# Four modulation vectors as products on the token partitions, with three quarters of the last one loaded after the expert gathers

## The chip, the cores and the metric
The kernel runs on the 8 cores of one Trainium2 chip. Each core owns 64 of the 512 tokens and works without talking to the others; every core reads all the weights. The metric is the device time of the slowest core in microseconds (us), as the median of several runs.

## The reference, cut to what matters
One layer of a diffusion backbone, all in float32, 1024 features. Six modulation vectors come from one product of the conditioning vector, and each token passes two sub-layers:

```python
sh1x, sc1x, gt1x, sh2x, sc2x, gt2x = jnp.split(
    (jax.nn.silu(c) @ w_mod[l] + b_mod[l])[:, None, :], N_MOD, axis=-1)
hx = modulate(rms_norm(x, g_pre1[l]), sh1x, sc1x)        # h * (1 + scale) + shift
...                                                      # v, q, kv, u, gates, attention
y = merge(o_a, o_b, zx[..., OFF_GA:OFF_GB], zx[..., OFF_GB:], w_pa[l], w_pb[l], w_o[l])
x = x + gt1x * rms_norm(y, g_post1[l])
hx2 = modulate(rms_norm(x, g_pre2[l]), sh2x, sc2x)
x = x + gt2x * rms_norm(peer(hx2, w_pq[l], k1[l], k2[l], u_exp[l], v_exp[l]), g_post2[l])
```

`w_mod` has 6 x 1024 columns, so each of the six vectors costs a 4 MB weight. `peer` scores product keys, picks 16 experts for each of 8 heads and each token, dots the token with each expert's u row, and sums the v rows with those weights.

## The kernel before, in words
Weights pass through a ring of 1 MB pieces (`raw`, 12 slots, and three borrowed slots of `uv`). SyncE (SP) issues the loads in the order `LOADS` (line 314); before a piece goes into a used slot, SP waits for the count of pieces that TensorE (PE) has used (`piece_used`), and nothing behind a waiting load is issued. PE uses the pieces in its own written order. No scheduler is at work: every engine's order is the code's.

A modulation chunk (`mod0` to `mod11`, 512 columns, two pieces each) is a product with `silu_c` as 32 columns of weights, four k-tiles side by side in the array (`half`, line 385). ScalarE (ACT) copies the sum to `stk`, four small products turn it to features on partitions (`turn`, line 441), VectorE (DVE) adds the bias (line 934). For the scale, gate and shift of the second half of the layer, and the last gate, the vector is needed again with features along the free axis: DVE multiplies it into eight diagonal blocks (`diag_vec`, line 1066), and two products with ones (`spread`, line 432) spread it over the token rows.

The wide projections (`u`, `ga`, `gb`, `pa`, `pb`, `o`: four pieces each, `wide`, line 405) put the tokens' first 512 columns on partitions 0 to 63 and the last 512 on 64 to 127. In the stretch around the change PE runs: `ga`, values, `mod8`, attention values, `gb`, `mod9`, `pa`, `mod4`, `mod5`, `pb`, `mod6`, `mod7`, the merge `m`, `o`. Then two norms on ACT and DVE (lines 858 to 1108) with tiny sums on PE (`norm_sums`, line 663), the turn of `h2` (line 424), `pq0`, its scores, and DVE's choice of the first 16 experts. Only then does GpSimd (POOL) issue gathers (line 362): 64 slots, each a 1 MB row gather of u and v, through a ring of 8. The last slot is split into a u half and a v half.

For each slot DVE dots (line 1176), ACT applies gelu (line 910), DVE builds a scaled diagonal (line 1183) and PE adds the v rows (line 710), which frees the slot. `pq2`, `pq3` and the remaining choices run between the slots. At the end: squares of the sum (line 918), a sum over rows (line 715), a root (line 747), the last DVE step (line 1208) and two 128 KB stores from SP and ACT.

## Time and profile before

| what | value |
|---|---|
| median of 3 runs | 429.41 us (428.94 to 453.13) |
| profiled execution, its own time | 429.57 us |
| span of the profiled core (core 3, the slowest) | 427.4 us |
| spans of the 8 cores | 423.2 to 427.4 us |
| PE, DVE, ACT, POOL busy | 318.2, 185.1, 83.2, 88.7 us |
| DMA | 138.81 MB, mean 325 GB/s |

The profiled execution is 2.2 us longer than its span. The busy shares say which engine works most over all; the kernel has two stages with different limits, so the shares of a stage are read from a table by stretches, and the order of events from timelines. Where a row of PE says "idle before", the releaser behind it names what ended that idle time. The last row of each stage tells more than the shares: the first gather, the last gather's dot, and the store.

### The profile page before, as it was taken

Reading aid. Unit: us, or ns where it says so; the run is one execution under the profiler, and the core shown is the slowest. Engines: PE = TensorE matmul, PEld = TensorE weight load, DVE = VectorE, ACT = ScalarE, POOL = GpSimd, SP = SyncE. Lnnn points to the kernel's source line nnn. Section 1 sums busy time; section 2 is a strip of 40 time slices with the busy share of each in tenths; the row PEclk is TensorE's granted clock in tenths of the full one; section 3 lists DMA queues with packets and bytes.
Section 4 is the critical chain, followed back from the end, with each engine's and each line's share of the span. In section 5 each row is a group of like instructions: output and inputs, shape, how many; then the busy total and the mean of one; then the engine's idle time right before and its main releaser. Section 6 shows DMA issues by size and latency. Waiting matters only on the chain.

```text
span 427.4 us, 3664 instructions; the slowest of 8 cores (423.2 to 427.4 us)
## 1 busy us (share of the span) xinstructions
PE 318.2 (74%) x1294; PEld 122.0 (29%) x1294; DVE 185.1 (43%) x449; ACT 83.2 (19%) x191; POOL 88.7 (21%) x79
## 2 busy tenths in 40 slices
...
PEclk9999999999999999697955966585655565555566
DMA  8999999999999999999999999999999999999991
GB/s 205 326 342 347 309 353 338 332 333 349 344 317 351 340 344 329 340 345 350 314 321 324 343 330 346 343 344 334 337 305 331 340 341 343 343 340 344 340 307 29
DMA packets 20420, 138.81 MB, mean 325 GB/s; under 512 B 2545, under 2 KB 2993, under 8 KB 4274
## 3 DMA queue, kind: packets, MB, share of 16 engines
...
q8 instruction: 10, 0.16, 0.1%
q14 instruction: 8, 0.07, 0.1%
HBM read 138.31 MB, written 0.26 MB: 324 GB/s over the span
## 4 chain that ended last, share of the span: by engine, by line
PE 45%; DMA 40%; DVE 6%; issue 4%; ACT 2%; POOL 1%; SPq 0%; DVEq 0%; ACTq 0%; POOLq 0%
DMA uv<-in_experts,idx 37%; PE PS L385 11%; PE PS L405 10%; PE PS L462 4%; PE PS L710 4%; DMA raw<-in_mod 3%; PE PS L441 3%; PE PS L577 2%; PE PS L576 2%; POOL uv L362 1%; PE PS L616 1%; DVE wkv L293 1%; PE PS L432 1%; PE PS L506 1%; DVE uv L1176 1%
## 5 line engine op out<-in xcount | busy, mean ns | idle before, releaser
L710 PE MATMUL PS<-uv,diag 128*64 128x512 f32 x256 | 112.9, 982 | 76.2 <-DVE diag L1183 76.2
L362 POOL DMA_INDIRECT uv<-in_experts,idx x63 | 80.0, 1269 | 290.2 <-DVE idx L1156 184.2
L1176 DVE SCALAR_TENSOR_TENSOR uv<-uv,h2n 128x1024 f32<-128x1024 f32 x64 | 78.4, 1225 | 82.3 <-DMA uv<-in_experts,idx 81.8
L710 PEld LDWEIGHTS PS<-uv,diag 128*64 128x64 f32 x256 | 18.0, 189 | 162.3 <-DVE diag L1183 147.8
L910 ACT ACTIVATE dots<-dots 128x1 f32<-128x1 f32 x64 | 13.0, 203 | 176.3 <-DVE uv L1176 176.3
L385 PE MATMUL PS<-raw,silu_c 128*32 128x512 f32 x184 | 26.5, 680 | 11.5 <-DMA raw<-in_mod 11.5
L934 DVE TENSOR_TENSOR modT<-PS,vecs 128x8 f32<-128x8 f32 x12 | 2.0, 166 | 64.5 <-PE PS L441 64.5
L462 PE MATMUL PS<-wkv,xT_all 128*128 128x192 f32 x96 | 19.3, 364 | 3.2 <-DVE wkv L293 3.2
L385 PE MATMUL PS<-raw,h2T 128*64 128x512 f32 x64 | 20.2, 785 | 0.8 <-ACTq L744 0.8
L1183 DVE TENSOR_SCALAR diag<-stacked_i,dots,gate_w 128x64 f32<-128x64 f32 x64 | 19.9, 311 | 1.1 <-ACT dots L910 1.1
L462 PEld LDWEIGHTS PS<-wkv,xT_all 128*128 128x128 f32 x96 | 18.1, 216 | 6.5 <-DMA xT_all<-in_xT_all 4.8
L730 ACT COPY stk<-PS 128x512 f32<-128x512 f32 x16 | 9.4, 585 | 50.0 <-PE PS L385 50.0
L405 PE MATMUL PS<-raw,hT 128*64 128x512 f32 x80 | 18.4, 597 | 0.0
L441 PEld LDWEIGHTS PS<-pick,stk 128*128 128x128 f32 x96 | 13.9, 222 | 13.1 <-ACT stk L730 7.3
L441 PE MATMUL PS<-pick,stk 128*128 128x2 f32 x96 | 14.8, 276 | 2.1 <-ACT stk L730 2.1
L1026 DVE TENSOR_REDUCE top_s<-PS 128x1 f32<-128x768 f32 x4 | 3.8, 957 | 17.8 <-PE PS L577 17.8
L957 DVE TENSOR_REDUCE ssum<-sq 128x128 f32<-128x1024 f32 x6 | 11.3, 1931 | 0.4 <-ACT sq L761 0.4
L385 PEld LDWEIGHTS PS<-raw,silu_c 128*32 128x32 f32 x184 | 4.6, 114 | 23.1 <-issue 19.7
L385 PE MATMUL PS<-raw,hT 128*128 128x512 f32 x24 | 11.1, 605 | 0.0
L385 PEld LDWEIGHTS PS<-raw,h2T 128*64 128x64 f32 x64 | 5.9, 185 | 14.8 <-issue 13.5
L405 PE MATMUL PS<-raw,mT 128*64 128x512 f32 x32 | 9.1, 732 | 0.0
L405 PEld LDWEIGHTS PS<-raw,hT 128*64 128x64 f32 x80 | 5.4, 136 | 9.9 <-issue 9.8
...
## 6 DMA issues: line engine op xcount, KB each, us to landing
raw<-in_mod SPq DMA_DIRECT2D x23, 1024.0 KB, 23.5
raw<-in_pq SPq DMA_DIRECT2D x8, 1024.0 KB, 31.9
raw<-in_ga SPq DMA_DIRECT2D x4, 1024.0 KB, 24.3
raw<-in_o SPq DMA_DIRECT2D x4, 1024.0 KB, 26.6
xT_all<-in_xT_all SPq DMA_DIRECT2D x3, 1024.0 KB, 24.9
raw<-in_v SPq DMA_DIRECT2D x3, 1024.0 KB, 18.7
raw<-in_u SPq DMA_DIRECT2D x3, 1024.0 KB, 18.8
raw<-in_gb SPq DMA_DIRECT2D x3, 1024.0 KB, 28.9
```

The lines of the kernel that those rows point to most:

```text
L362: nc.gpsimd.indirect_dma_start(out=uv[:, n % N_UV, :], out_offset=None, in_=inp["experts"], in_offset=bass.IndirectOffsetOnAxis(ap=idx[:, ...
L385: last = nc.tensor.matmul(stack_bank(c)[rows, :], columns[:, k, 0:width], w[:, k - h * HALF, :], start=k < groups, stop=k >= KD - groups)
L405: last = nc.tensor.matmul(half_rows(h, b), tokens[:, k, 0:OWN], w[:, k % 2, h * CH:(h + 1) * CH], start=k == 0, stop=k == KD - 1)
L441: last = nc.tensor.matmul(turn_bank(c)[:, n * width:(n + 1) * width], stacked(c)[:, n * P:(n + 1) * P], adds, start=True, stop=True)
L462: last = nc.tensor.matmul(kv_bank(t // 2)[:, t % 2, :], xT_all[:, t // 2, k, t % 2 * P:(t % 2 + 1) * P], wkv[:, int(t >= NXT), k, :], star ...
L576: nc.tensor.matmul(PS[:, b + n, 0:k1 - k0], q, ckvT[:, k0:k1], start=True, stop=False)
L710: last = nc.tensor.matmul(half_rows(h, 6), diag[:, n % 8, :], uv[:, n % N_UV, D + h * CH:D + (h + 1) * CH], start=n == 0, stop=n == SLOTS - 1)
L730: nc.scalar.copy(stacked(c), stack_bank(c)).then_inc(stack_read[PROJ.index(c) % 2], 1)
L910: nc.scalar.activation(dots[:, n:n + 1], dots[:, n:n + 1], ACT.Gelu_apprx_tanh).then_inc(sem("acts_set"), 1)
L957: nc.vector.tensor_reduce(ssum[:, t * P:(t + 1) * P], sq[t % 2][:, :, :].rearrange("p k t -> p t k"), AX.X, ALU.add).then_inc(sem("ssum_se ...
L1176: nc.vector.scalar_tensor_tensor(out=u, in0=u, scalar=1.0, in1=h2n[:, :], op0=ALU.mult, op1=ALU.mult, accum_out=dots[:, n:n + 1]).then_inc ...
L1183: nc.vector.tensor_scalar(diag[:, n % 8, :], stacked_i[:, :], dots[:, n:n + 1], gate_w[:, n:n + 1], ALU.mult, ALU.mult).then_inc(sem("diag ...
```

## The change: what it does
`mod4` to `mod11` are gone as chunks of 512 columns with 32 columns of weights. Their weights are laid out as four 4 MB matrices `sc2`, `gt1`, `sh2` and `gt2` and multiplied by `silu_w`, in which all 64 token columns hold the same silu(c), so that each token row gets the vector at once. The biases come in through a product with `rows_in` (14 rows of 512) that starts the sum (`spread_rows`, line 432); the three norm gains are spread in the same way. The turns, the modulation copies on ACT, the bias additions and `diag_vec` go for these vectors. `o` stands between the first and second half of `sh2`, and the last two quarters of `sh2` follow the two norm sums. The last quarter of `gt2` is cut in two: of its five pieces one is loaded ahead of `pq2` and used at slot 38, the other four (1, 1, 0.5 and 0.5 MB) are loaded after SP has waited for slot 62's gather, and used after everything else on PE. The last gather is one whole gather again.

```diff
-GT2_AT, NAT_AT, GATE_AT = 9, 38, 44
...
+GATE_AT = 38
...
+ROW_OF = {"sc2": 0, "gt1": 2, "sh2": 4, "gt2": 6, "g_pre2": 8, "g_post1": 10, "g_post2": 12}
+ROWS = 14
...
+ORDER = ["mod2", "mod3", "mod0", "mod1", "latent", "v0", "uq", "uk", "v1", "u", "ga", "sc2", "gb", "pa", "gt1", "pb", "sh2", "o", "pq0", "pq1", "pq2", "pq3", "gt2"]
...
+WIDE = ("u", "ga", "gb", "pa", "pb", "o", "sc2", "gt1", "sh2")
+parts = lambda c: 1 if c in ("uk", "uv") else 4 if c in WIDE else 5 if c == "gt2" else 2
+pieces = lambda *chunks: [(c, h) for c in chunks for h in range(parts(c))]
+late = [("gt2", h) for h in range(1, 5)]
...
+USED = pieces(*ORDER[:ORDER.index("sh2")]) + pieces("sh2")[0:2] + pieces("o") + pieces("sh2")[2:4] + pieces("pq0", "pq1", "pq2", "pq3", "gt2")
...
+LOADS = pieces("mod2", "mod3", "latent", "mod0", "mod1", "uq", "uk", "v0") + [p for p in USED[PIECE_AT["v1", 0]:] if p not in late and p != ("gt2", 0)]
+LOADS.insert(LOADS.index(("pq2", 0)), ("gt2", 0))
+LOADS += late
...
+                if (c, h) == late[0]:
+                    sp.wait_ge(uv_in[(SLOTS - 2) % N_UV], 16 * ((SLOTS - 2) // N_UV + 1))
...
+                src = inp[c][h] if c != "gt2" or h < 3 else inp[c][3][:, (h - 3) * D:(h - 2) * D]
...
-                if n < SLOTS - 1:
-                    nc.gpsimd.indirect_dma_start(out=uv[:, n % N_UV, :], out_offset=None, in_=inp["experts"],
-                                                 in_offset=bass.IndirectOffsetOnAxis(ap=idx[:, n:n + 1], axis=0)).then_inc(uv_in[n % N_UV], 16)
...
-            pool.wait_ge(sem("idx_last_set"), 2)
...
+                nc.gpsimd.indirect_dma_start(out=uv[:, n % N_UV, :], out_offset=None, in_=inp["experts"],
+                                             in_offset=bass.IndirectOffsetOnAxis(ap=idx[:, n:n + 1], axis=0)).then_inc(uv_in[n % N_UV], 16)
...
+                        if c in ROW_OF:
+                            spread_rows(c, b, stop=False)
...
+                    ks = range(2 * q, 2 * q + 2) if c != "gt2" or q < 3 else [q + 3]
+                    for k in ks:
                         for h in range(2):
-                            last = nc.tensor.matmul(half_rows(h, b), tokens[:, k, 0:OWN], w[:, k % 2, h * CH:(h + 1) * CH], start=k == 0, stop=k == KD - 1)
...
+            def spread_rows(c, b, stop):
+                for h in range(2):
+                    last = nc.tensor.matmul(half_rows(h, b), ident[0:ROWS, ROW_OF[c] + h:ROW_OF[c] + h + 1].to_broadcast([ROWS, OWN]), rows_in[:, :], start=True, stop=stop)
+                return last
...
-                pe.wait_ge(sem("vec_set"), SPREADS.index(c) + 1)
                 turn_free(c)
-                for h in range(2):
-                    last = nc.tensor.matmul(half_rows(h, 2 + TURNS.index(c) % 2), ones[:, 0:OWN], diag_vec[:, 4 * h:4 * h + 4, :].rearrange("p k f -> p (k f)"), start=True, stop=True)
-                last.then_inc(turned, 1)
+                spread_rows(c, 2 + TURNS.index(c) % 2, stop=True).then_inc(turned, 1)
...
+            spread("g_pre2")
...
-            half("mod8", 0, silu_c, COLS)
+            wide("sc2", (0, 1), silu_w)
             turn_nat("u", u_nat, "u_set")
-            half("mod8", 1, silu_c, COLS)
+            wide("sc2", (2, 3), silu_w)
...
-            turn("mod8")
+            spread("g_post1")
...
-            mod("mod9")
             pe.wait_ge(sem("oa_set"), 1)
             wide("pa", (0, 1), uT)
-            turn("mod9")
             pe.wait_ge(sem("own_set"), 1)
             turn_free("x")
             for k in range(KD):
                 last = nc.tensor.matmul(half_rows(k // HALF, 2 + TURNS.index("x") % 2)[:, k % HALF * P:(k % HALF + 1) * P], xT_own[:, k, :], ident[:, :], start=True, stop=True)
             last.then_inc(turned, 1)
             wide("pa", (2, 3), uT)
-            mod("mod4")
-            half("mod5", 0, silu_c, COLS)
-            turn("mod4")
-            spread("a2")
-            half("mod5", 1, silu_c, COLS)
+            wide("gt1", (0, 1), silu_w)
+            spread("g_post2")
+            wide("gt1", (2, 3), silu_w)
             pe.wait_ge(sem("ob_set"), 1)
-            wide("pb", (0, 1), obT)
-            turn("mod5")
-            wide("pb", (2, 3), obT)
-            mod("mod6")
-            half("mod7", 0, silu_c, COLS)
-            turn("mod6")
-            spread("gt1")
-            half("mod7", 1, silu_c, COLS)
-            turn("mod7")
+            wide("pb", range(4), obT)
+            wide("sh2", (0,), silu_w)
             turn_nat("m", gb_nat, "m_set")
-            spread("sh2")
+            wide("sh2", (1,), silu_w)
             pe.wait_ge(sem("mT_set"), 1)
             wide("o", range(4), mT)
...
             norm_sums(0)
+            wide("sh2", (2,), silu_w)
             norm_sums(1)
+            wide("sh2", (3,), silu_w)
...
-            mod("mod10")
             scored(1)
-            mod("mod11", between="mod10")
-            turn("mod11")
...
-                if n == NAT_AT:
-                    spread("gt2")
+                if n == GATE_AT:
+                    wide("gt2", (0,), silu_w)
...
+            wide("gt2", range(1, 5), silu_w)
...
+            proj_done(dve, "sh2")
+            chain(nc.vector.scalar_tensor_tensor(out=h2_nat[:, :], in0=spare[:, :], scalar=st(S_NR + 1), in1=stack_bank("sh2"), op0=ALU.mult, op1=ALU.add))
...
-            dve.wait_ge(sem("nat_set"), 1)
-            dve.wait_ge(sem("y_squared"), 1)
-            chain(nc.vector.tensor_tensor(y_out[:, :], bank(6), gt2_nat[:, :], ALU.mult))
             dve.wait_ge(sem("y_root"), 1)
+            dve.wait_ge(sem("g2_copied"), 1)
             chain(nc.vector.reciprocal(st(S_YR), st(S_YR)))
-            nc.vector.scalar_tensor_tensor(out=y_out[:, :], in0=y_out[:, :], scalar=st(S_YR), in1=x1_nat[:, :], op0=ALU.mult, op1=ALU.add).then_inc(sem("out_done"), 1)
+            chain(nc.vector.scalar_tensor_tensor(out=z[:, :], in0=bank(6), scalar=st(S_YR), in1=g2_nat[:, :], op0=ALU.mult, op1=ALU.mult))
+            proj_done(dve, "gt2")
+            chain(nc.vector.tensor_tensor(z[:, :], stack_bank("gt2"), z[:, :], ALU.mult))
+            nc.vector.tensor_tensor(y_out[:, :], z[:, :], x1_nat[:, :], ALU.add).then_inc(sem("out_done"), 1)
```

PE from the product that was `mod6` to the first scores, before (a name like `mT` or `silu_c` is the tokens' side, `raw` and `uv` the weights' slots, `gb_nat` the merged gates):

```order
L385 MATMUL PS<-raw,silu_c 32x512 x12
L441 MATMUL PS<-pick,stk 128x2 x4
L432 MATMUL PS<-diag_vec,ones 64x512 x2
L385 MATMUL PS<-uv,silu_c 32x512 x4
L441 MATMUL PS<-pick,stk 128x2 x4
L424 MATMUL PS<-ident,gb_nat 128x128 x4
L432 MATMUL PS<-diag_vec,ones 64x512 x2
L405 MATMUL PS<-raw,mT 64x512 x16
L663 MATMUL PS<-stat,stacked_i 64x1 x4
L424 MATMUL PS<-ident,h_nat 128x128 x4
L385 MATMUL PS<-raw,h2T 64x512 x8
```

and now, the same place, with `silu_all` as silu of the conditioning and `rows_in` as the bias rows:

```order
L432 MATMUL PS<-rows_in,ident 64x512 x2
L407 MATMUL PS<-raw,silu_all 64x512 x4
L426 MATMUL PS<-ident,gb_nat 128x128 x4
L407 MATMUL PS<-raw,silu_all 64x512 x4
L407 MATMUL PS<-raw,mT 64x512 x4
L407 MATMUL PS<-uv,mT 64x512 x4
L407 MATMUL PS<-raw,mT 64x512 x8
L659 MATMUL PS<-stat,stacked_i 64x1 x2
L407 MATMUL PS<-raw,silu_all 64x512 x4
L659 MATMUL PS<-stat,stacked_i 64x1 x2
L407 MATMUL PS<-raw,silu_all 64x512 x4
L426 MATMUL PS<-ident,h_nat 128x128 x4
```

The turns and spreads between are gone, `o` starts after two quarters of `sh2`, and the other two quarters stand behind the two norm sums, the last of them ahead of the turn of `h_nat`.

SP's loads over the same stretch to the end, before:

```order
L314 DMA raw<-in_mod 128x2048 x3
L314 DMA uv<-in_mod 128x2048
L314 DMA raw<-in_o 128x2048 x4
L314 DMA raw<-in_pq 128x2048 x4
L314 DMA raw<-in_mod 128x2048 x4
L314 DMA raw<-in_pq 128x2048 x4
```

and now (`sh`, `gt` are `sh2`, `gt2`):

```order
L319 DMA raw<-in_sh 128x2048 x2
L319 DMA raw<-in_o 128x2048
L319 DMA uv<-in_o 128x2048
L319 DMA raw<-in_o 128x2048 x2
L319 DMA raw<-in_sh 128x2048 x2
L319 DMA raw<-in_pq 128x2048 x4
L319 DMA raw<-in_gt 128x2048
L319 DMA raw<-in_pq 128x2048 x4
L319 DMA raw<-in_gt 128x2048 x2
L319 DMA raw<-in_gt 128x1024 x2
```

Four loads of `gt` now stand behind all of `pq`, and only there is the wait for slot 62.

PE at the end of the program, before:

```order
L675 MATMUL PS<-kT,turn_q 128x128 x2
L710 MATMUL PS<-uv,diag 64x512 x30
L432 MATMUL PS<-diag_vec,ones 64x512 x2
L710 MATMUL PS<-uv,diag 64x512 x52
L715 MATMUL PS<-stat,stacked_i 64x1 x2
```

and now:

```order
L432 MATMUL PS<-rows_in,ident 64x512 x2
L407 MATMUL PS<-raw,silu_all 64x512 x4
L703 MATMUL PS<-uv,diag 64x512 x52
L708 MATMUL PS<-stat,stacked_i 64x1 x2
L407 MATMUL PS<-raw,silu_all 64x512 x12
```

Twelve products of `gt2` now stand behind the last sum over rows; one quarter stands among the slots.

## Rows read from the trace of the kernel before
**Rows 1.** The page's slices: TensorE's granted clock and the DMA share, in tenths.
```profile
PEclk9999999999999999697955966585655565555566
DMA  8999999999999999999999999999999999999991
```

**Rows 2.** SP's timeline, start and length in us, of loads of pq0, pq1, then pq2, pq3.
```profile
154.01 10.59 SPq L314 DMA_DIRECT2D raw<-in_pq  x4
...
180.47 7.71 SPq L314 DMA_DIRECT2D raw<-in_pq  x4
```

**Rows 3.** Landing of the first load of each of those two rows: last number, us after issue.
```profile
raw<-in_pq SPq DMA_DIRECT2D x1, 1024.0 KB, 31.2
...
raw<-in_pq SPq DMA_DIRECT2D x1, 1024.0 KB, 30.4
```

**Rows 4.** Timelines of POOL and DVE: first gather, first dot, dots of slots 62 and 63.
```profile
213.37 1.14 POOL L362 DMA_INDIRECT uv<-in_experts,idx  x1 [184.24 <-DVE idx L1156]
...
222.94 1.23 DVE L1176 SCALAR_TENSOR_TENSOR uv<-uv,h2n 128x1024 f32<-128x1024 f32 x1 [9.32 <-DMA uv<-in_experts,idx]
...
416.16 1.23 DVE L1176 SCALAR_TENSOR_TENSOR uv<-uv,h2n 128x1024 f32<-128x1024 f32 x1 [0.91 <-DMA uv<-in_experts,idx]
...
417.89 1.22 DVE L1176 SCALAR_TENSOR_TENSOR uv<-uv,h2n 128x1024 f32<-128x1024 f32 x1
```

**Rows 5.** One stretch by engines (PE, PEld, DVE, ACT, POOL), then granted clock, DMA share, GB/s.
```profile
416.00:417.00 1.00, 0.38 (x2) 0.00 (x0) 0.84 (x1) 0.00 (x0) 0.00 (x0) 1.00 0.25 102
```

**Rows 6.** Groups of PE instructions from 118.1 to 176.8 us: busy us, mean ns, idle before.
```profile
L385 PE MATMUL PS<-raw,silu_c 128*32 128x512 f32 x88 | 10.7, 599 | 0.0
L441 PE MATMUL PS<-pick,stk 128*128 128x2 f32 x48 | 6.3, 254 | 0.7 <-ACT stk L730 0.7
...
L432 PE MATMUL PS<-diag_vec,ones 128*64 128x512 f32 x12 | 4.1, 774 | 1.1 <-DVE diag_vec L1066 1.1
...
L405 PE MATMUL PS<-uv,hT 128*64 128x512 f32 x8 | 1.9, 605 | 2.7 <-ACTq L736 2.7
...
L385 PE MATMUL PS<-uv,silu_c 128*32 128x512 f32 x8 | 1.1, 604 | 0.0
```

**Rows 7.** PE's timeline: second half of pb, last spreads, o, norm sums, turn, pq0.
```profile
162.30 3.65 PE L405 MATMUL PS<-raw,obT 128*64 128x512 f32 x16
...
169.58 1.08 PE L432 MATMUL PS<-diag_vec,ones 128*64 128x512 f32 x4
...
175.04 1.97 PE L432 MATMUL PS<-diag_vec,ones 128*64 128x512 f32 x4 [1.13 <-DVE diag_vec L1066]
176.80 9.10 PE L405 MATMUL PS<-raw,mT 128*64 128x512 f32 x32
...
189.28 0.28 PE L663 MATMUL PS<-stat,stacked_i 128*64 128x1 f32 x4 [2.31 <-ACT squares_out L862]
190.98 0.97 PE L424 MATMUL PS<-ident,h_nat 128*128 128x128 f32 x4 [1.42 <-DVE h_nat L1108]
192.74 6.25 PE L385 MATMUL PS<-raw,h2T 128*64 128x512 f32 x16 [0.79 <-ACTq L744]
```

**Rows 8.** PE's timeline around pq3: products of one slot, then pq3.
```profile
274.68 1.98 PE L710 MATMUL PS<-uv,diag 128*64 128x512 f32 x4 [1.14 <-DVE diag L1183]
276.44 5.34 PE L385 MATMUL PS<-raw,h2T 128*64 128x512 f32 x16
```

**Rows 9.** Timeline of the end: last sum over rows, last DVE step, SP's store.
```profile
422.44 0.38 PE L715 MATMUL PS<-stat,stacked_i 128*64 128x1 f32 x4 [0.78 <-ACT y_sq L918]
...
423.43 0.75 DVE L1208 SCALAR_TENSOR_TENSOR y_out<-y_out,stat,x_nat 128x512 f32<-128x512 f32 x1
...
424.20 0.52 SPq L324 DMA_DIRECT2D out<-y_out  x1
```

**Rows 10.** Landing of that store: last number, us after issue.
```profile
out<-y_out SPq DMA_DIRECT2D x1, 128.0 KB, 2.4
```

**Rows 11.** PE's timeline at the kernel's start: the third loaded piece.
```profile
15.40 1.08 PE L385 MATMUL PS<-raw,silu_c 128*32 128x512 f32 x4 [1.01 <-DMA raw<-in_mod]
```

More of the change, by code:

```diff
@@ L72 @@
-WIDE = ("u", "ga", "gb", "pa", "pb", "o")
-parts = lambda c: 1 if c in ("uk", "uv") else 4 if c in WIDE else 2
-pieces = lambda chunks: [(c, h) for c in chunks for h in range(parts(c))]
-USED = pieces(ORDER)
+GATE_AT = 38
+C_BMOD, C_C, C_PRE1, C_GQ, C_GKV, C_SGU, C_END = 0, 16, 32, 40, 42, 43, 51
+ROW_OF = {"sc2": 0, "gt1": 2, "sh2": 4, "gt2": 6, "g_pre2": 8, "g_post1": 10, "g_post2": 12}
+ROWS = 14
+ORDER = ["mod2", "mod3", "mod0", "mod1", "latent", "v0", "uq", "uk", "v1", "u", "ga", "sc2", "gb", "pa", "gt1", "pb", "sh2", "o", "pq0", "pq1", "pq2", "pq3", "gt2"]
@@ L79 @@
+LOADS.insert(LOADS.index(("pq2", 0)), ("gt2", 0))
+LOADS += late
 PROJ = [c for c in ORDER if c not in ("latent", "uq", "uk")]
 STACKED = [c for c in PROJ if c[0:3] == "mod" or c[0:2] == "pq"]
-TURNS = ["mod2", "mod3", "mod0", "mod1", "u", "mod8", "mod9", "x", "mod4", "a2", "mod5", "mod6", "gt1", "mod7", "m", "sh2", "h2", "pq0", "pq1", "mod10", "mod11",
-         "pq2", "pq3", "gt2"]
-SPREADS = ["a2", "gt1", "sh2", "gt2"]
+TURNS = ["mod2", "mod3", "mod0", "mod1", "g_pre2", "u", "g_post1", "x", "g_post2", "m", "h2", "pq0", "pq1", "pq2", "pq3"]
@@ L86, in places @@
 def places():
     held, count, slot_of, load_of, before = {}, {}, {}, {}, {}
-    for n, (c, h) in enumerate(pieces(LOADS)):
+    for n, (c, h) in enumerate(LOADS):
         free = [*range(N_RAW)]
-        if n < pieces(LOADS).index(("pq0", 0)):
+        if n < LOADS.index(("pq0", 0)):
             free += [N_RAW + 5, N_RAW + 6]
-            if n >= pieces(LOADS).index(("u", 2)):
+            if n >= LOADS.index(("u", 2)):
                 free.append(N_RAW + 3)
@@ L222, in layer @@
         h2T = over("h2T", "sga", 0, [P, KD, OWN])
+        y_out = over("y_out", "sgb", 0, [P, CH])
+        y_sq = over("y_sq", "sga", 0, [P, CH])
         mT = over("mT", "uT", 0, [P, KD, OWN])
@@ L400, in wide @@
                         stack_free(c)
+                        if c in ROW_OF:
+                            spread_rows(c, b, stop=False)
                     piece_loaded(pe, c, q)
                     w = loaded(c, q).rearrange("p (k n) -> p k n", k=2)
-                    for k in range(2 * q, 2 * q + 2):
+                    ks = range(2 * q, 2 * q + 2) if c != "gt2" or q < 3 else [q + 3]
+                    for k in ks:
                         for h in range(2):
-                            last = nc.tensor.matmul(half_rows(h, b), tokens[:, k, 0:OWN], w[:, k % 2, h * CH:(h + 1) * CH], start=k == 0, stop=k == KD - 1)
+                            last = nc.tensor.matmul(half_rows(h, b), tokens[:, k, 0:OWN], w[:, k - ks[0], h * CH:(h + 1) * CH], start=k == 0 and c not in ROW_OF, stop=k == KD - 1)
                     last.then_inc(piece_used, 1)
@@ L1156, in choose @@
                     nc.vector.scalar_tensor_tensor(out=idx[:, mine], in0=chosen[:, 0, :], scalar=float(NK), in1=chosen[:, 1, :], op0=ALU.mult, op1=ALU.add).then_inc(sem("idx_set"), 1)
-                    if j == PAIRS - 1:
-                        last = slice(TOP - 1, TOP)
-                        chain(nc.vector.scalar_tensor_tensor(out=expert_last[:, :], in0=chosen[:, 0, last], scalar=float(NK), in1=chosen[:, 1, last], op0=ALU.mult, op1=ALU.add))
-                        for i in range(2):
-                            nc.vector.tensor_scalar(idx_last[:, i:i + 1], expert_last[:, :], 2.0, float(i), ALU.mult, ALU.add).then_inc(sem("idx_last_set"), 1)
                     dve.wait_ge(sem("soft_out"), j + 1)
```

103 lines of the change are left out of this document (31 added, 72 removed).

## The prediction
> **What bounds the kernel now.** I read the slices of the page first. The DMA share is nine tenths or more in every slice but the first and the last [rows 1]: transfers run without a gap from the start to about 416 us, so up to there time is bytes. Next, where loads end and gathers begin. The first load of pq0 is issued at 154.01 and lands 31.2 us later, at 185.2; the first of pq2 lands at 180.47 + 30.4 = 210.9 [rows 2, 3]. Between issue and landing lie some 30 us of queue, so SP's waits cost nothing. The first gather is issued at 213.37, while loads are still landing; its dot starts at 222.94 and that of slot 62 at 416.16 [rows 4]: 193.2 us for 62 slots, 3.12 us for each MB. DVE waits for every gather, and PE for DVE; neither sets the pace. Then the tail. At 416 to 417 DMA is down to 0.25 of its share [rows 5]: the last bytes are through. From slot 62's dot to the span's end at 427.4 pass 11.24 us: dot of slot 63 at 417.89, last sum over rows done at 422.8, last DVE step 423.43 + 0.75, store from 424.20, 3.2 us to the end [rows 4, 9].
>
> The second thing to read is what starts the gathers: PE's chain through o, the norms and pq0. There PE's clock is at half (1.2 of 2.4 GHz) for part of the slices from 171 and from 192 us, which show 6 and 7 tenths [rows 1].
>
> **The change: what it takes from the gathers' end.** The same weights are loaded, but 3 MB of them behind the gathers: 3 x 3.12 = 9.4 us earlier for slot 62's dot, if no gap opens between loads and gathers. The 28 KB of bias rows are nothing beside 138 MB.
>
> Where does the load part end? The after kernel's last load ahead of the gathers, the second of pq3, has the place in the row of loads that the first of pq2 has now (three pieces fewer ahead; the small ones are the same), so it lands at 210.9 too. The shortest transfer, the 128 KB store, lands 2.4 us after issue [rows 10], 0.4 of it data at 325 GB/s, so start and receipt take about 2.0; POOL adds 1.14 [rows 4]. A first gather issued at G opens a gap of G + 3.1 - 210.9 = G - 207.8.
>
> **PE up to o.** From 118.1 to the start of o at 176.8 the groups of the eight old half-vectors are 10.7 + 1.1 (products), 6.3 (turns), 4.1 (spreads), with 0.7 + 1.1 + 2.7 of waits [rows 6]: 26.7. Each record overlaps the next by 0.07 (162.30 + 3.65 against 165.88), about 1.0 over fifteen pieces: 25.7. The wait of 2.7 is that of gb for the bank of ga, read by ACT after the attention values; ACT now reads ga before them, under sc2. New are ten quarters at half of 3.58 (the x16 row at full clock [rows 7]), 17.9, and six spreads (three biases, three gains) at 1.01 (the 1.08 row [rows 7]), 6.1: 24.0. The wait for m's copy lies under the second quarter of sh2. So o starts 1.7 us earlier, at 175.1. It took 9.10 [rows 7], in the slice with 6 tenths [rows 1]; without the waits before it I take full clock, 7.2. Its end: 182.3 instead of 185.9. The pieces of o move up by 2 MB in the queue, so they are not what it waits for.
>
> **Norms.** PE has now the two last quarters of sh2 there. The first fits into the 2.31 us of idle time before the second norm sum; the second starts after that sum, 3.4 us behind o's end (189.28 - 185.9), and ends at 5.45, while h2's last step (0.75) started at 4.3 before, as its turn stands at 5.1. That step now starts at 5.5: +1.25 us. From the turn to pq0 go 1.4 us at full clock: pq0 starts at 182.3 + 6.3 + 1.4 = 190.0, after its landing (185.2, next piece 3.1 later). It took 6.25, mostly at half [rows 7]. In the 5 us before the turn PE had two sums of 0.28; now it works 4.1 of 6.3, so I take full clock, 3.6. At half it is 6.25, the other bound. pq0 ends at 193.6 against 199.0; the first gather follows at 213.37 - 5.4 = 208.0. Gap: 0.2. With pq0 at half, 3.2.
>
> **Among the slots.** One quarter of gt2 and its bias are 12 instructions at 0.49 (half of 1.97/2 [rows 8]), 5.9 us, about what pq3 takes (5.34), which opens no DMA gap now: nothing. gt2's turns and diagonal on DVE go, also hidden.
>
> **Tail.** Let T be slot 62's dot. SP is released then. The last gather is whole: its dot starts between T + 1.7 (as now) and T + 3.1; most bytes are through, so T + 2.2. The last row sum ends 4.93 later (422.82 - 417.89), T + 7.1. Then PE has 24 instructions. From a cold start 4 + 16 took 281.78 - 274.68 = 7.1 us [rows 8], and four more at 0.22 make 8.0; 4 + 32 around o took 10.86, less twelve at 0.22, 8.2 [rows 7]. I take 8.1: done at T + 15.2. All at full clock they take 5.4, all at half 11.8. The transfers end at 9.4 + 2.0 = T + 11.4 by the store's row; by the kernel's start, where the third MB was in 14.2 us after the first issue at 1.20 [rows 11], at T + 14.2. With 0.9 for the last k-tile neither passes T + 15.2. Then two DVE steps of 0.7 and 0.75 with their releases, 1.6, and 3.2 for the store: T + 20.0. Tail: +8.8.
>
> The clock row says that PE runs half, then full after some 5 us of dense work (o, pq3). The Trainium skill (TensorE: Matmul & The Clock Gate, section "HAM oscillation — how this bites in real kernels") says more: bursts that each wait for a DMA start cold every time. By that rule the four pieces would be at half throughout, 11.8 instead of 8.1; by the rows PE has a backlog of one or two pieces when it arrives, and works through. That is rival C.
>
> **Sum.** -9.4 + 0.2 + 8.8 = -0.4 on the profiled execution's 429.57 (0.16 above the median): 429.2. The two halves of the change cancel: the bytes leave the front and come back at the end, where PE works them off alone.
>
> **Rivals**
> - **A, forecast (50%)**: as summed, 429.2, by itself 427 to 432.
> - **B, warm tail (17%)**: PE enters at full clock, and the clock is granted in full at 416 to 417 [rows 5]. It then ends with the last landing, T + 12.9; tail +6.5: 426.9. Against it: the last sum over rows took 0.38 where the like sum at the norms took 0.28 [rows 7, 9], so PE was cold there.
> - **C, cold tail (12%)**: 11.8 for the products, tail +12.5: 432.9.
> - **D, pq0 stays at half (12%)**: gap 3.2: 432.2. For it: the slice from 192 shows 7 tenths, after the like idle time.
> - **E, the norms turn into a PE wait (6%)**, the slower side. If the clock falls before o's end, the quarters of sh2 cost 3.9 each and both stand before h2: the second sum at 5.3 instead of 3.6, h2's turn at 10.1 instead of 5.0, o 9.1 and pq0 6.25. First gather at 216.8, gap 9.0, and 429.57 - 9.4 + 9.0 + 8.8 = 438.0. It decides from a first gather later than 207.8 on, one for one.
> - **F, the change does not shorten the gathers (3%)**: their end stays (a limit that is not bytes), the tail comes on top: 438.4. Against it: the DMA share of 9 in every slice.
>
> **Numbers.** 2% of 429.4, about what a measurement of this kernel can tell from no change, is 8.6 us. Faster than 420.8 is in no case: it would need the tail at its shortest and no receipt, 2%. Slower than 438.0: half of E and F and what I have not seen, 5%. Within: 93%. The range that holds 8 in 10 takes A with B, D and most of C: 425.5 to 435.5.
>
> **What would show it.** In the changed profile: slot 62's dot near 407 (front right) or still near 416 (F); the first gather at 208, and the DMA share around 210 without a gap (D, E if later); `o` at 7.2 us and pq0 at 3.6 (else clock); the last 24 instructions about 8 us long, at half and then full, behind pieces that have landed; the store about 20 us after slot 62's dot. Wrong would be a PE idle in the tail behind the loads, a DMA gap before the gathers of more than 3 us, or h2's step waiting for PE longer than 2 us.

## The result
The changed kernel takes 433.53 us (median of 4, 432.69 to 434.34), the kernel before 429.41 on the same chip (median of 3): ratio 1.0098, 95% interval 1.0071 to 1.0124. It is 4.1 us slower, inside the range of 425.5 to 435.5, but the forecast of 429.2 said no change, and there is one. (Now and then a pair of cores runs slower, whatever the kernel; such executions, and such cores of a profile, are left out of every number below.)

The profiled execution took 433.42 us, its slowest core, core 7, a span of 431.6. The page's slices, as [rows 1], with GB/s as a third row:

```profile
PEclk9999999999999999999558585756555585655658
DMA  7999999999999999999599999999999999999992
GB/s 203 322 348 339 324 341 345 326 342 335 333 343 351 339 335 336 349 339 325 160 296 342 344 342 346 342 347 333 322 325 345 341 345 334 346 337 336 324 307 71
```

Two things are new. Before, DMA showed 9 in every slice between the first and the last; now the slice from 205 us shows 5, with 160 GB/s where its neighbours have 325 and 296. And the clock row is full to the 19th slice: the slices in front of the gathers that showed 6 and 7 tenths are gone.

PE's timeline through o, the norms and pq0 on core 7, which answers to [rows 7] (start, length, line, operation, idle before and its releaser):

```profile
175.66 1.89 PE L407 MATMUL PS<-raw,mT 128*64 128x512 f32 x8
177.38 1.89 PE L407 MATMUL PS<-uv,mT 128*64 128x512 f32 x8
179.09 3.60 PE L407 MATMUL PS<-raw,mT 128*64 128x512 f32 x16
...
183.62 1.92 PE L407 MATMUL PS<-raw,silu_all 128*64 128x512 f32 x8
...
186.21 1.92 PE L407 MATMUL PS<-raw,silu_all 128*64 128x512 f32 x8
...
189.21 0.65 PE L426 MATMUL PS<-ident,h_nat 128*128 128x128 f32 x4 [1.08 <-DVEq L1079]
...
190.66 3.65 PE L384 MATMUL PS<-raw,h2T 128*64 128x512 f32 x16 [0.80 <-ACTq L738]
```

o takes 7.0 us at full clock, a quarter of the shift stands behind each norm sum, and pq0 takes 3.65 where it took 6.25 on core 3 (5.7 in the mean over the cores). POOL's and DVE's timelines on core 7: first gather, first dot, the dots of slots 62 and 63, as [rows 4]:

```profile
208.69 1.14 POOL L366 DMA_INDIRECT uv<-in_experts,idx  x1 [179.10 <-DVE idx L1127]
...
216.94 1.23 DVE L1140 SCALAR_TENSOR_TENSOR uv<-uv,h2n 128x1024 f32<-128x1024 f32 x1 [8.19 <-DMA uv<-in_experts,idx]
...
410.34 1.23 DVE L1140 SCALAR_TENSOR_TENSOR uv<-uv,h2n 128x1024 f32<-128x1024 f32 x1 [1.35 <-DMA uv<-in_experts,idx]
...
413.73 1.22 DVE L1140 SCALAR_TENSOR_TENSOR uv<-uv,h2n 128x1024 f32<-128x1024 f32 x1 [1.56 <-DMA uv<-in_experts,idx]
```

From the first dot to slot 62's pass 193.4 us, as before on core 3 (193.2); in the mean over the cores 193.9 against 193.0. Since each core's gathers start at a time of their own, the rest is told in means over the cores. Slot 62's dot comes at 409.17 instead of 414.11: 4.9 us earlier, where 9.2 had been summed. From it to the span's end pass 20.22 us instead of 11.19: +9.0. Together +4.1 on the mean span, and +4.1 is what the medians show. So in the mean the tail cost what was forecast, and half of what the front was to give is missing. (Between the slowest cores, core 3 before and core 7 now, the front gave 5.8, from 416.16 to 410.34, and the tail went from 11.2 to 21.3.)

**Where the front's gain went.** Core 7 in stretches of 1 us (busy PE, PEld, DVE, ACT, POOL; granted clock; DMA share; GB/s):

```profile
204.00:205.00 1.00, 0.55 (x4) 0.52 (x4) 0.93 (x5) 0.87 (x2) 0.00 (x0) 1.00 0.96 336
205.00:206.00 1.00, 0.16 (x2) 0.00 (x0) 0.90 (x6) 0.99 (x3) 0.00 (x0) 1.00 0.66 279
206.00:207.00 1.00, 0.00 (x0) 0.00 (x0) 0.93 (x3) 0.11 (x2) 0.00 (x0) 0.51 0.31 131
207.00:208.00 1.00, 0.00 (x0) 0.00 (x0) 0.93 (x3) 0.00 (x0) 0.00 (x0) 0.50 0.08 33
...
210.00:211.00 1.00, 0.00 (x0) 0.00 (x0) 0.00 (x0) 0.17 (x1) 0.89 (x1) 0.50 0.04 8
211.00:212.00 1.00, 0.00 (x0) 0.00 (x0) 0.00 (x0) 0.00 (x0) 0.73 (x2) 0.50 0.80 180
212.00:213.00 1.00, 0.00 (x0) 0.00 (x0) 0.00 (x0) 0.00 (x0) 0.73 (x2) 0.50 0.77 287
```

The share falls from 205 on, is almost nothing from 207 to 211, and 180 GB/s is what the gathers' first full microsecond moves. Now the last load ahead of them. SP's timeline, the row of four whose last is that load:

```profile
173.42 7.93 SPq L319 DMA_DIRECT2D raw<-in_pq  x4
```

And the landing of that last one, in us after issue:

```profile
raw<-in_pq SPq DMA_DIRECT2D x1, 1024.0 KB, 29.0
```

It is issued at 181.0 and so lands at 210.0; 210.9 was forecast. But from 207 on the share is 0.08 and less: nearly all of the engines were through. The queues' packets from 208 to 212 us (packets, MB, share of 16 engines):

```profile
q0 software_dynamic: 23, 0.19, 20.9%
q1 hardware_dynamic: 6, 0.04, 2.4%
```

Six packets are all that the loads still move in these 4 us. The shares of 0.06 and 0.04 are those of about one engine in 16, so I read the rows like this: the landing is that of the last of the 16 engines, and behind a queue of 29 us that one is 3 to 4 us later than most. That is core 7. Over the eight cores the last load lands between 206.9 and 210.0, in the mean at 208.6, and up to its landing 1.8 to 4.1 us of DMA time are already unused, in the mean 3.0. The Trainium skill (DMA: Bandwidth & Descriptors, section "Why a DMA increments its semaphore by 16 and not by 1") has a mechanism that fits: each engine that takes part counts for itself, and only the full count says that all data has landed. The trace has no row for a single engine, so that the engines end apart is argued from the shares and packets, not shown.

Over all cores, the DMA engines left 0.1 us unused of the 20 from 202 to 222 before, and 5.0 us after (20 x (1 - mean share)): 3.0 before the last landing and 2.0 behind it, until the gathers' transfers fill the engines. 9.2 forecast less 4.9 measured is 4.3. That is the first theory, **the hole**: the queues are empty when the gathers start, and the time lost there is the missing gain. Its rivals: **bytes** (the order of the bytes is worth nothing, any load ahead of the gathers costs its time, and something else in the changed kernel slowed them), and **the tail alone** (what makes the kernel slower is the late work, and a hole would not cost).

### The profile page after: what moved, and what is told of

Same layout as the page of the kernel before. It is cut to its first block, busy times and chain, and to the rows that moved or that the text cites. A ratio compares the mean times of both kernels' runs of the same rounds, so it can differ in the third digit from the quotient of the medians.

```text
span 431.6 us, 3502 instructions; the slowest of 8 cores (427.2 to 431.6 us)
## 1 busy us (share of the span) xinstructions
PE 323.5 (75%) x1242; PEld 120.9 (28%) x1242; DVE 180.3 (42%) x434; ACT 78.8 (18%) x183; POOL 87.7 (20%) x77
## 4 chain that ended last, share of the span: by engine, by line
PE 47%; DMA 36%; DVE 8%; issue 5%; POOL 2%; ACT 1%; SPq 0%; DVEq 0%; POOLq 0%; ACTq 0%
DMA uv<-in_experts,idx 33%; PE PS L407 17%; PE PS L384 6%; PE PS L467 4%; PE PS L703 4%; DMA raw<-in_mod 3%; PE PS L432 2%; PE PS L582 2%; PE PS L446 2%; PE PS L581 2%; POOL uv L366 2%; PE PS L623 1%; DVE uv L1140 1%; DVE wkv L295 1%; PE PS L511 1%
## 5 line engine op out<-in xcount | busy, mean ns | idle before, releaser
L703 PE MATMUL PS<-uv,diag 128*64 128x512 f32 x256 | 109.7, 963 | 81.4 <-DVE diag L1147 81.3
L366 POOL DMA_INDIRECT uv<-in_experts,idx x64 | 81.5, 1273 | 285.4 <-DVE idx L1127 179.1
L407 PE MATMUL PS<-raw,silu_all 128*64 128x512 f32 x112 | 30.6, 690 | 0.0
L467 PE MATMUL PS<-wkv,xT_all 128*128 128x192 f32 x96 | 19.6, 369 | 3.2 <-DVE wkv L295 3.2
L384 PE MATMUL PS<-raw,silu_all 128*32 128x512 f32 x64 | 11.8, 830 | 12.0 <-DMA raw<-in_mod 12.0
L1147 DVE TENSOR_SCALAR diag<-stacked_i,dots,gate_w 128x64 f32<-128x64 f32 x64 | 19.9, 311 | 1.1 <-ACT dots L893 1.1
L407 PE MATMUL PS<-raw,hT 128*64 128x512 f32 x88 | 20.2, 598 | 0.0
L384 PE MATMUL PS<-raw,h2T 128*64 128x512 f32 x64 | 18.3, 718 | 0.8 <-ACTq L738 0.8
L407 PEld LDWEIGHTS PS<-raw,silu_all 128*64 128x64 f32 x112 | 8.2, 156 | 18.8 <-issue 18.8
L917 DVE TENSOR_TENSOR modT<-PS,vecs 128x8 f32<-128x8 f32 x4 | 0.7, 166 | 25.8 <-PE PS L446 25.8
L940 DVE TENSOR_REDUCE ssum<-sq 128x128 f32<-128x1024 f32 x6 | 11.2, 1925 | 0.0
L384 PE MATMUL PS<-raw,hT 128*128 128x512 f32 x24 | 11.1, 605 | 0.0
L724 ACT COPY stk<-PS 128x512 f32<-128x512 f32 x8 | 4.7, 586 | 29.5 <-PE PS L384 29.5
L407 PEld LDWEIGHTS PS<-raw,hT 128*64 128x64 f32 x88 | 5.9, 136 | 11.2 <-issue 11.1
L432 PE MATMUL PS<-rows_in,ident 14*64 14x512 f32 x28 | 8.4, 679 | 0.0
## 6 DMA issues: line engine op xcount, KB each, us to landing
raw<-in_v SPq DMA_DIRECT2D x3, 1024.0 KB, 19.3
```

The lines of the kernel that those rows point to most:

```text
L366: nc.gpsimd.indirect_dma_start(out=uv[:, n % N_UV, :], out_offset=None, in_=inp["experts"], in_offset=bass.IndirectOffsetOnAxis(ap=idx[:, ...
L384: last = nc.tensor.matmul(stack_bank(c)[rows, :], columns[:, k, 0:width], w[:, k - h * HALF, :], start=k < groups, stop=k >= KD - groups)
L407: last = nc.tensor.matmul(half_rows(h, b), tokens[:, k, 0:OWN], w[:, k - ks[0], h * CH:(h + 1) * CH], start=k == 0 and c not in ROW_OF, st ...
L432: last = nc.tensor.matmul(half_rows(h, b), ident[0:ROWS, ROW_OF[c] + h:ROW_OF[c] + h + 1].to_broadcast([ROWS, OWN]), rows_in[:, :], start= ...
L467: last = nc.tensor.matmul(kv_bank(t // 2)[:, t % 2, :], xT_all[:, t // 2, k, t % 2 * P:(t % 2 + 1) * P], wkv[:, int(t >= NXT), k, :], star ...
L703: last = nc.tensor.matmul(half_rows(h, 6), diag[:, n % 8, :], uv[:, n % N_UV, D + h * CH:D + (h + 1) * CH], start=n == 0, stop=n == SLOTS - 1)
```

## The experiments
Eleven kernels ran, on three chips on which the kernel before took 429.3, 429.4 and 429.1 us. Each edit is shown against the changed kernel. All numbers in one place: mean over the cores of the profile, in us; "unused" is the DMA engines' unused time from 202 to 222; "tail" is from slot 62's dot to the span's end.

| kernel | first gather | unused | slot 62's dot | tail | time, median (executions) |
|---|---|---|---|---|---|
| before | 211.0 | 0.1 | 414.1 | 11.2 | 429.4 (3) |
| changed | 208.2 | 5.0 | 409.2 | 20.2 | 433.5 (4) |
| filler2 | 208.8 | 0.4 | 410.4 | 19.8 | 433.9 (3) |
| late0 | 208.2 | 0.1 | 414.1 | 18.7 | 437.3 (1) |
| nolate | 208.1 | 5.2 | 409.2 | 13.5 | 426.8, 428.9 |
| ahead | 208.8 | 0.0 | 414.2 | 11.3 | 428.3 (7) |
| delay_changed | 210.8 | 7.9 | 411.6 | 19.9 | 435.0, 437.2 |
| delay_ahead | 211.4 | 0.1 | 414.5 | 11.2 | 428.4 (4) |
| midway (6 cores) | 208.2 | 5.2 | 418.9 | 11.1 | 434.9 (1) |
| sh2_changed (4 cores) | 213.4 | 11.2 | 414.1 | 19.6 | 437.7 (1) |
| sh2_first | 213.5 | 1.7 | 414.6 | 11.3 | 429.0, 429.6 |
| warm (6 cores) | 208.1 | 5.0 | 409.3 | 18.3 | 432.3, 434.7 |
| split | 208.5 | 5.9 | 409.3 | 19.3 | 434.1 (3) |

**filler2: 2 MB that nobody reads, into the hole.**

```diff
                 if (c, h) == late[0]:
+                    for f in range(2):
+                        sp.wait_ge(piece_used, BEFORE[PIECE_AT["gt2", f + 1]] + 1)
+                        sp.dma_start(raw[:, SLOT_OF[PIECE_AT["gt2", f + 1]], :], inp["gt2"][f]).then_inc(sem("filler_in"), 16)
+                    sp.wait_ge(sem("filler_in"), 16 * 2)
                     sp.wait_ge(uv_in[(SLOTS - 2) % N_UV], 16 * ((SLOTS - 2) // N_UV + 1))
```

> The changed kernel, and behind its last load ahead of the gathers 2 MB more are loaded (a second copy of gt2's weights, read by nobody, into two free slots of the ring). Theory 'hole' (the loads run out at 206 us, the gathers' first bytes come at 211, so the DMA engines have nothing to do): the 2 MB (6.2 us of DMA time) fall into the hole and cost 0 to 1 us against the changed kernel: 433.5 to 434.5. Rival 'bytes' (the front is bound by bytes with no hole worth naming, and the gathers' end is late for another reason): each MB costs 3.1 us, 439.7.

Ratio to the kernel before 1.0099 (1.0062 to 1.0137), that of the changed kernel. Core 7 of it:

```profile
205.00:210.00 5.00, 0.00 (x0) 0.00 (x0) 2.59 (x8) 1.81 (x4) 1.99 (x2) 0.50 1.00 320
210.00:215.00 5.00, 0.00 (x0) 0.00 (x0) 0.00 (x0) 0.00 (x0) 3.84 (x5) 0.50 0.97 360
```

The hole is shut, and two more MB cost slot 62's dot 1.2 us. By bytes they cost 6.2; less 4.6 of unused time that they fill, 1.6. The time is 433.9, in the range expected of the hole, and not 439.7. The rival "bytes" falls: the time was there to be had.

**late0: the late pieces are loaded ahead of the gathers, but still used at the end.**

```diff
-                if (c, h) == late[0]:
-                    sp.wait_ge(uv_in[(SLOTS - 2) % N_UV], 16 * ((SLOTS - 2) // N_UV + 1))
```

> The changed kernel without SP's wait for slot 62: the last four pieces of gt2 are loaded right behind pq3, ahead of the gathers; PE uses them where it did, at the very end. 'Hole': slot 62's dot goes back by the 5 us that the move really brought (cores' mean 409.2 to about 414), the end of the kernel from there stays 20 us, since PE's 24 products set it and not the loads: 438 to 439. 'Bytes': slot 62's dot goes back by the full 9.4 us, 442.9. If the late landing of the loads set the end, the time behind slot 62's dot would fall below 18 us.

Slot 62's dot goes back by 4.9 us, not by 9.4: 9.4 for the 3 MB, less 4.8 of unused time that they fill, makes 4.6. Moving 3 MB behind the gathers bought just what this undoes. One thing was expected wrong: the tail is 18.7, not 20, and the time 437.3, not 438 to 439. Slot 63's dot comes 2.49 behind slot 62's instead of 2.95, and the 24 products take 6.7 us in the mean instead of 7.6; on cores 3, 4 and 6 they take 5.35, all at full clock.

**nolate: three quarters of the last gate are neither loaded nor used** (that part of the sum is left out of the output).

```diff
+                if (c, h) in late:
+                    continue
...
-            wide("gt2", range(1, 5), silu_w)
```

> The changed kernel without the four late pieces of gt2, neither their loads nor their products (three quarters of the last gate's sum are left out). Slot 62's dot stays (cores' mean 409), the row sum ends at +8.1, the three DVE steps and the store follow: +13.3 instead of +20.2, 426.5. If the late loads disturbed the last gather (3.4 us behind slot 62 on core 7, where 2.2 were forecast) it comes earlier too: 425.5. If something else sets the end, less than 5 us are gained.

The front is that of the changed kernel (unused 5.2, dot 409.2), the tail falls from 20.2 to 13.5. So the late pieces, loads and products together, cost 6.7 us of tail. What is left over the 11.2 of before is the last gather in one piece (the dots of slots 62 and 63 lie 2.55 us apart instead of 1.73) and two DVE steps more at the end, of 0.69 us each.

**ahead: the change without its late part.** SP's wait for slot 62 is gone. All of gt2 is loaded ahead of the gathers and used among slots 38 to 52, the gate meets the gain at slot 57, and the last gather is split as before.

```diff
-GATE_AT = 38
+GATE_PLACES = (38, 42, 46, 50, 52)
...
-                if (c, h) == late[0]:
-                    sp.wait_ge(uv_in[(SLOTS - 2) % N_UV], 16 * ((SLOTS - 2) // N_UV + 1))
...
-                if n == GATE_AT:
-                    wide("gt2", (0,), silu_w)
+                if n in GATE_PLACES:
+                    wide("gt2", (GATE_PLACES.index(n),), silu_w)
...
-            wide("gt2", range(1, 5), silu_w)
```

> The changed kernel with gt2 loaded wholly ahead of the gathers, its five pieces multiplied among the slots (38, 42, 46, 50, 52), the gate multiplied with its gain at slot 57, and the last gather split in two as before: the products on the token partitions and the place of o remain, the late part is gone. 'Hole': first gather 4 us earlier than in the kernel before and worth nothing, since the bytes are the same: slot 62's dot near 414, 11.2 us behind it, 429.5 (428.5 to 430.5). Rival 'the new products cost': about 433 as in the changed kernel.

Ratio to before 0.9981 (0.9968 to 0.9995): 0.8 us faster than before, and 5 faster than the changed kernel. 429.5 was expected. Its page shows no gap:

```profile
DMA  7999999999999999999999999999999999999981
```

The products on the token partitions and o between the halves of the shift are thus worth 0.2% at most: they move the first gather by 2.2 us, but 3 MB stand in the queues at that time, and slot 62's dot stays at 414.2. The 0.8 us do not come from the gathers: the mean of the cores' spans is 425.5 us against 425.6 before, the slowest core's is 0.4 shorter, and the rest lies outside the spans (an execution is 1.8 us longer than its slowest span, before 2.2). Where that comes from stays open.

**delay_changed and delay_ahead: the hole made wider.** Eight copies of 128 x 128 on POOL ahead of its first gather, in the changed kernel and in "ahead".

```diff
+                if n == 0:
+                    for k in range(8):
+                        nc.gpsimd.tensor_copy(pad[:, :], ident[:, :]).then_inc(sem("padded"), 1)
+                        pool.wait_ge(sem("padded"), k + 1)
```

> The changed kernel with eight small copies on POOL between the first indices and the first gather, an estimated 3.5 us. 'Hole': the DMA engines wait for that gather, so all of it is paid: 437. Rival 'queue' (what is lost is lost in the ramp of the gathers, not in waiting for the first): under 1.5 us are paid, below 435.

> The same copies in the kernel 'ahead', where gt2 is loaded wholly before the gathers. 'Hole': loads cover the delay, since they end some 9 us later than in the changed kernel; 0 to 1 us: 428.6 to 429.6. If the gathers' start as such set the end, 432.

POOL's timeline and two stretches, core 7 of delay_changed:

```profile
207.08 2.77 POOL L364 COPY pad<-ident 128x128 f32<-128x128 f32 x8 [178.29 <-DVE idx L1132]
210.14 1.14 POOL L371 DMA_INDIRECT uv<-in_experts,idx  x1 [0.29 <-POOL pad L364]
```

```profile
205.00:210.00 5.00, 0.00 (x0) 0.00 (x0) 2.21 (x7) 1.66 (x2) 2.34 (x8) 0.50 0.11 46
210.00:215.00 5.00, 0.00 (x0) 0.00 (x0) 0.00 (x0) 0.00 (x0) 3.96 (x4) 0.50 0.61 208
```

In the changed kernel the first gather comes 2.6 us later, unused time grows by 2.9 and slot 62's dot moves by 2.4. Each microsecond of delay is paid, for 0.9 of its length. In "ahead" the first gather comes 2.6 us later too, slot 62's dot moves by 0.3, and the time stays (0.9979, 0.9963 to 0.9996). The time of the changed one is less than the 437 that was expected in one of two executions, 435.0; the dot says it with less noise.

**midway: "ahead", but its last four pieces are issued only after slot 16's gather.** The hole is there, and no late work. The edit shown is beside those of "ahead".

```diff
-                    sp.wait_ge(uv_in[(SLOTS - 2) % N_UV], 16 * ((SLOTS - 2) // N_UV + 1))
+                    sp.wait_ge(uv_in[16 % N_UV], 16 * (16 // N_UV + 1))
```

> The kernel 'ahead' with the last four pieces of gt2 (3 MB) issued only after slot 16's gather has landed; they are used among the slots as there, so there is no late work on PE. 'Hole': the bytes cost what they cost, but the hole before the gathers is back: slot 62's dot 4.9 us later than in 'ahead' (cores' mean 414.2 to 419), 433.5. Rival 'tail only' (only PE's late products make the changed kernel slow): 428.6.

Two stretches of its core 7:

```profile
205.00:210.00 5.00, 0.12 (x2) 0.00 (x0) 3.40 (x13) 2.58 (x5) 1.15 (x1) 0.59 0.21 90
210.00:215.00 5.00, 0.00 (x0) 0.00 (x0) 0.00 (x0) 0.13 (x1) 3.85 (x5) 0.50 0.64 210
```

The hole is back on core 7 (0.21 and 0.64), the tail stays at 11.1, slot 62's dot comes 4.7 us later than in "ahead", and the time is 434.9 (one execution; 433.5 was expected). "The tail alone" falls: the same bytes, the same work, and only the order of the transfers has changed.

**sh2_changed and sh2_first: the whole shift ahead of o**, in the changed kernel and in "ahead".

```diff
-USED = pieces(*ORDER[:ORDER.index("sh2")]) + pieces("sh2")[0:2] + pieces("o") + pieces("sh2")[2:4] + pieces("pq0", "pq1", "pq2", "pq3", "gt2")
+USED = pieces(*ORDER[:ORDER.index("sh2")]) + pieces("sh2", "o") + pieces("pq0", "pq1", "pq2", "pq3", "gt2")
...
-            wide("sh2", (1,), silu_w)
+            wide("sh2", (1, 2, 3), silu_w)
...
-            wide("sh2", (2,), silu_w)
...
-            wide("sh2", (3,), silu_w)
```

> The changed kernel, but all four quarters of the shift's product stand ahead of o, none between. In the changed kernel two quarters of 1.92 us fill o's norms and only 1.3 us of the second lies open, so this order should start the gathers 2.3 to 2.7 us later. If the queues lie idle ahead of the gathers, that is the hole made wider, and all of it is paid: the last but one slot's dot goes from 409.2 to about 411.7 (mean of the cores), the time from 433.5 to about 436. If the hole is not what sets the pace (the gathers would pull the same bytes in the same time from wherever the loads end), the time stays at 433.5.

> The same order of the shift and o, in the version that loads all of the last gate ahead of the gathers (428.58 us). The gathers start 2.3 to 2.7 us later there too, but 3 MB of loads still stand in the queues then. Theory of the idle queues: no change, 428 to 429.3 us, the last but one slot's dot at 414.2 as before. Rival, in which the order of o is worth its time wherever it stands: about 431 us.

Core 4 of sh2_changed, then of sh2_first:

```profile
208.00:213.00 5.00, 0.94 (x7) 0.61 (x5) 4.58 (x17) 2.22 (x5) 0.06 (x1) 0.71 0.00 0
213.00:218.00 5.00, 0.00 (x0) 0.00 (x0) 0.00 (x1) 1.40 (x2) 3.92 (x4) 0.50 0.47 147
```

```profile
208.00:213.00 5.00, 1.65 (x12) 1.32 (x12) 4.66 (x16) 1.97 (x4) 0.00 (x0) 0.79 0.97 292
213.00:218.00 5.00, 0.00 (x0) 0.00 (x0) 0.64 (x4) 1.66 (x2) 3.44 (x4) 0.50 0.63 226
```

The expected start of the gathers was wrong: they come 5.2 and 4.6 us later, not 2.3 to 2.7. The order costs the 2.5 of PE work, and pq0 falls back to half clock: on core 4 of sh2_changed it takes 5.10 us instead of 3.65, with nothing but two sums and the turn of h2 on PE between o and pq0. The time of sh2_changed, 437.7, lies behind the 436 expected as its gathers do. What follows from the start holds. In the changed kernel DMA moves nothing for 5 us, and slot 62's dot moves by 4.9 for 5.2. In "ahead", where a beginning of a hole shows (1.7 us unused), it moves by 0.4 for 4.6. So o between the halves of the shift is worth 4 to 5 us in the changed kernel and nothing to speak of where loads cover it.

**The tail.** Two more tests of the changed kernel: **warm** puts two products into an unused bank ahead of each of the last six slots' products and of the row sum, **split** cuts the last gather in two as before.

```diff
+                if n >= SLOTS - 6:
+                    for h in range(2):
+                        nc.tensor.matmul(half_rows(h, 3), silu_w[:, 0, :], g2_nat[:, :], start=True, stop=True)
```

```diff
+                if n < SLOTS - 1:
...
+            for i, arrived in enumerate((uv_in[n % N_UV], sem("last_v_in"))):
+                nc.gpsimd.indirect_dma_start(out=uv[:, n % N_UV, i * D:(i + 1) * D], out_offset=None, in_=inp["experts"].rearrange("e (i d) -> (e i) d", i=2),
+                                             in_offset=bass.IndirectOffsetOnAxis(ap=idx_last[:, i:i + 1], axis=0)).then_inc(arrived, 16)
```

> The changed kernel with two products of 512 columns that nobody reads ahead of each of the last six slots' products and one more pair ahead of the last row sum, so that TensorE is busy as it enters the tail. If the clock is the price: the 24 last products take 5.4 to 6.5 instead of 7.0 to 8.4 us, and PE waits for the last two landings (10 to 12 us behind slot 62's dot): 431 to 432. If the landings of the late loads set the end already, nothing: 433.5. If the added products delay the last slots, 434 or more.

> The changed kernel with the last slot's gather in two halves as in the kernel before. The last two slots' dots lay 2.95 us apart in the changed kernel, and lie 1.73 apart where the gather is split, so the tail should shorten by about 1.2 us (from 20.2 to 19.0), and the time to about 432.3. If the four late loads, not the row sum, set the start of the late products, nothing is gained: 433.5.

The late products of the changed kernel, of warm and of split, all on core 7 (in the first fence the row sum ahead of them):

```profile
418.36 0.38 PE L708 MATMUL PS<-stat,stacked_i 128*64 128x1 f32 x4 [0.79 <-ACT y_sq L901]
418.60 8.26 PE L407 MATMUL PS<-raw,silu_all 128*64 128x512 f32 x24
```

```profile
416.83 1.94 PE L407 MATMUL PS<-raw,silu_all 128*64 128x512 f32 x8 [0.92 <-DMA raw<-in_gt]
420.14 3.65 PE L407 MATMUL PS<-raw,silu_all 128*64 128x512 f32 x16 [1.38 <-DMA raw<-in_gt]
```

```profile
415.10 1.94 PE L414 MATMUL PS<-raw,silu_all 128*64 128x512 f32 x8
418.03 3.07 PE L414 MATMUL PS<-raw,silu_all 128*64 128x512 f32 x12 [0.99 <-DMA raw<-in_gt]
421.26 1.08 PE L414 MATMUL PS<-raw,silu_all 128*64 128x512 f32 x4 [0.16 <-DMA raw<-in_gt]
```

Both remove what they meant to. In warm the 24 products are at full clock, on core 7 5.6 us instead of 8.3; in split slot 63's dot comes 1.75 us behind slot 62's instead of 2.95. In both PE then waits for the late loads on most cores, so the tail shortens by 1.9 and 1.0 us only, and the time not measurably: 1.0102 (1.0054 to 1.0149) and 1.0115 (1.0084 to 1.0146). Clock, last gather and late loads end close together; taking away one uncovers the next. Whether both edits at once would do more wasn't tried. 432.3 was expected of split, and 431 to 432 of warm; both missed.

## Why the prediction was wrong
**The step that failed is the gap between loads and gathers, which the prediction put at 0.2 us.** It reckoned it as G + 3.1 - 210.9: the gather's issue at G = 208.0, 3.1 for the start of a gather and the receipt of the last load together (the 128 KB store's row [rows 10] and POOL's 1.14), and the landing at 210.9. What the runs show in its place is 4.3 us more, and 5.0 us of unused engines. Two things are in that.

The first is the core. All of the prediction's rows are of core 3, and core 3 was the latest of the eight: first gather at 213.37 where the mean is 211.0, landing of pq2's first load at 210.9 where the mean is 208.9, slot 62's dot at 416.16 where the mean is 414.1. On core 3 itself the first gather came when forecast, the last load landed at 209.8, and the dot came 6.8 us earlier than before. Core 3 of the changed kernel, first gather, slot 62's dot, and the last load's landing after its issue at 180.3:

```profile
208.00 1.14 POOL L366 DMA_INDIRECT uv<-in_experts,idx  x1 [178.49 <-DVE idx L1127]
409.35 1.22 DVE L1140 SCALAR_TENSOR_TENSOR uv<-uv,h2n 128x1024 f32<-128x1024 f32 x1 [1.37 <-DMA uv<-in_experts,idx]
raw<-in_pq SPq DMA_DIRECT2D x1, 1024.0 KB, 29.5
```

The 5.4 us that the first gather was to gain are right for core 3 and not for the mean of the cores: there it moved by 2.8, from 211.0 to 208.2, while the landing stayed (208.9, 208.6). The prediction's own formula with the means gives 208.21 + 3.14 - 208.56 = 2.8. That is 2.6 of the 4.3.

The second is the ruler, and it is worth the other 1.7 (on core 3 the formula gives 1.3 and 2.6 are needed). The store's row says 2.0 us for start and receipt where a queue is empty. Ahead of the last load's landing, behind a deep queue, 1.8 to 4.1 us of DMA time were already unused, and the time of a landing does not show that. On core 7 the gathers' first bytes then came at 211, 2.3 us after the issue, with 180 GB/s in the first microsecond. How much of the 1.7 belongs to the end of the loads and how much to the start of the gathers isn't separated.

Rival D named a gap of 3.2 us and 432.2, but as the price of a slow pq0, which did not happen; the criterion "a DMA gap before the gathers of more than 3 us" is what came.

Point by point:
- **Bytes bound the gathers, 3.12 us for each MB**: held. 193.9 us for the same 62 slots in the mean, 193.0 before; late0 and filler2 return what 3.12 an MB makes of their loads, less the hole.
- **Front -9.2** (-9.4 + 0.2): -4.9. With 5.0 for the gap in place of 0.2 the sum gives -4.4.
- **o at 175.1, full clock, 7.2**: 175.66, full clock, 7.0 on core 7. **pq0 at 190.0, 3.6**: 189.45 to 190.66, and 3.65 on all eight cores. **First gather at 208.0**: 208.00 on core 3, 208.2 in the mean. The shift's quarters fit between the norms as worked out.
- **Tail 20.0 behind slot 62's dot**: 20.22 in the mean, 21.3 on core 7, the slowest. Slot 63's dot came 2.95 behind instead of 2.2, the products took 7.6 us (mean of seven cores; the eighth waited 0.18 for a load in between) instead of 8.1. These two misses, +0.75 and -0.5, nearly cancel, which is luck.
- **The clock in the tail**: half, then full. The stretches of core 7:

```profile
415.00:420.00 5.00, 3.61 (x12) 1.04 (x14) 1.20 (x3) 2.63 (x6) 0.00 (x0) 0.50 0.97 294
420.00:425.00 5.00, 5.00 (x16) 1.35 (x14) 0.04 (x1) 0.00 (x0) 0.00 (x0) 0.55 0.41 166
425.00:430.00 5.00, 1.86 (x10) 0.40 (x6) 1.38 (x2) 0.00 (x0) 0.00 (x0) 1.00 0.09 18
```

The granted clock is half (1.2 GHz) to 420, mostly half to 425, and full behind: rival C, 11.8 us at half throughout, did not come. The Trainium skill (TensorE: Matmul & The Clock Gate, section "HAM oscillation — how this bites in real kernels") tells of a kernel whose bursts are each shorter than the DMA wait behind them and start cold every time. In the changed kernel PE works the late pieces off with hardly a wait between them, so that case did not arise. split has both kinds. On core 7, in the rows above, waits of 0.99 and 0.16 us lie between three bursts, and all ran at full clock. On core 6 PE waited 2.85 us behind a burst of 1.94, and the 16 products after that took 5.35 us instead of 3.65, at a granted clock of 0.60 in their first 2 us; there the trace agrees:

```profile
422.30 5.35 PE L414 MATMUL PS<-raw,silu_all 128*64 128x512 f32 x16 [2.85 <-DMA raw<-in_gt]
```

- **"The two halves of the change cancel"**: they would, if the front gave 9.2. With a tail of +9.0 there was nothing to spare: a gap of more than 0.4 us makes the change a loss.
- **Among the slots nothing**: "ahead", with all of gt2 among the slots, shows it: its dot of slot 62 stands where that of the kernel before stood.
